# Holding back 4 MB of expert weights until the first gathered rows have landed

### What is the reference?

```python
def hier_moe(h, w_rg, b_rg, w_re, b_re, w_eg, w_eu, w_ed):
    ...
        lg = (t @ w_rg).astype(F32) + b_rg.astype(F32)
        pg = jax.nn.softmax(lg, axis=-1)
        oh_g = jax.nn.one_hot(jnp.argmax(lg, axis=-1), N_GROUPS, dtype=F32)
        p_top = jnp.sum(pg * oh_g, axis=-1)
        le = jnp.einsum('td,gde->tge', t, w_re).astype(F32) + b_re.astype(F32)
        le_sel = jnp.einsum('tge,tg->te', le, oh_g)
        top_v, top_i = lax.top_k(le_sel, TOP_K_IN_GROUP)
        w2 = jax.nn.softmax(top_v, axis=-1) * p_top[:, None]
        in_group = jnp.sum(jax.nn.one_hot(top_i, N_EXP_PER_GROUP, dtype=F32) * w2[..., None], axis=1)
        gate = (oh_g[:, :, None] * in_group[:, None, :]).reshape(-1, N_EXPERTS)
        hid = jax.nn.silu(jnp.einsum('td,edf->tef', t, w_eg)) * jnp.einsum('td,edf->tef', t, w_eu)
        return jnp.einsum('tef,efd->td', hid * gate[..., None].astype(hid.dtype), w_ed)
```

### Which lines change?

SyncE asks for the gate and up weights of pair 2's first expert as before. Then it waits until both first gathers (pairs 0 and 1) have landed, and only then asks for the gate and up weights of the second expert (2 MB) and the down weights of both (1 MB each). Nothing else is changed; each of the loads has the same size, buffer and semaphore.

```diff
         ex.load_gate_up(sp, 1, pair_ids(1), ex.gate_up_in[1], (0,))
         ex.load_down(sp, 1, pair_ids(1), ex.down_in[1])
-        ex.load_gate_up(sp, 2, pair_ids(2), ex.gate_up_in[2])
+        ex.load_gate_up(sp, 2, pair_ids(2), ex.gate_up_in[2], (0,))
+        for k in range(2):
+            sp.wait_ge(self.m.rows_gathered[k], 16)
+        ex.load_gate_up(sp, 2, pair_ids(2), ex.gate_up_in[2], (1,))
         ex.load_down(sp, 2, pair_ids(2), ex.down_in[2], (0,))
         sp.wait_ge(self.consts_read, 1)
         ex.load_down(sp, 2, pair_ids(2), ex.down_in[2], (1,))
```

### Where does the old version spend its time?

One profiled execution on the slowest core, in us unless ns is written; L12 is line 12 of the kernel. 1 busy time (PEld: TensorE's weight loads), 2 busy tenths in 40 slices (PEclk: granted clock), 3 DMA queues, 4 the chain that ended last, 5 costly groups with the idle time before them and its releaser, 6 DMA issues. The chain is left out here.

```text
span 1033.7 us, 14414 instructions
## 1 busy us (share of the span) xinstructions
PE 880.6 (85%) x5730; PEld 626.4 (61%) x5730; DVE 523.9 (51%) x876; ACT 354.3 (34%) x652; POOL 135.3 (13%) x154
## 2 busy tenths in 40 slices
PE   8999999998888876999998688699858997887880
PEld 6888888876665555887787566588724442323230
DVE  4587349926656664546555564452553442313234
ACT  5433314425465554645543244343211110100010
POOL 2000007830000000006023000000001111101000
PEclk9999999999999996999999699889869998988995
DMA  8221031557987749115141364645479999999938
GB/s 285 82 82 49 33 119 30 197 167 276 338 292 277 286 157 365 41 60 185 31 157 57 122 239 168 208 172 204 186 298 401 422 420 421 420 421 421 420 162 282
DMA packets 73239, 231.35 MB, mean 224 GB/s; under 512 B 22352, under 2 KB 23120, under 8 KB 58704
## 3 DMA queue, kind: packets, MB, share of 16 engines
q1 hardware_dynamic: 64048, 219.81, 56.0%
q0 software_dynamic: 4608, 9.45, 2.4%
q10 hardware_dynamic: 4512, 1.12, 0.5%
HBM read 218.94 MB, written 18.74 MB: 230 GB/s over the span
## 5 line engine op out<-in xcount | busy, mean ns | idle before, releaser
L2488 PE MATMUL bank<-gate_up,slot_rows_t 128*64 128x512 f32 x512 | 125.4, 646 | 27.1 <-DMA gate_up<-w_exp_up 24.6
L2488 PEld LDWEIGHTS bank<-gate_up,slot_rows_t 128*64 128x64 f32 x512 | 41.6, 148 | 108.6 <-issue 76.1
L403 PE MATMUL bank<-in_wh,in_hth 128*128 128x512 f32 x224 | 89.7, 401 | 2.2 <-DVE in_htl L323 2.2
L405 PE MATMUL bank<-in_wh,in_htl 128*128 128x512 f32 x224 | 88.0, 393 | 0.0
L404 PE MATMUL bank<-in_wl,in_hth 128*128 128x512 f32 x224 | 87.9, 392 | 0.0
L2716 DVE TENSOR_TENSOR slot_rows_t<-bank,g_moe 128x512 f32<-128x512 f32 x28 | 18.0, 686 | 130.6 <-PE bank L2482 130.6
L1417 PE MATMUL bank<-mid_wh,mid_hth 128*128 128x512 f32 x160 | 63.7, 398 | 5.5 <-DVE mid_wl L1583 5.5
L2502 PE MATMUL bank<-down,hidden_t 128*64 128x512 f32 x256 | 58.5, 597 | 8.4 <-issue 7.3
L1418 PE MATMUL bank<-mid_wl,mid_hth 128*128 128x512 f32 x160 | 63.0, 394 | 0.0
L2663 ACT ACTIVATE swish<-bank 128x256 f32<-128x256 f32 x16 | 6.2, 385 | 141.1 <-PE bank L2488 141.1
L1420 PE MATMUL bank<-mid_wh,mid_htl 128*128 128x512 f32 x128 | 50.4, 394 | 0.0
(11 more groups left out here) (375 smaller groups left out, 1875.3 us busy)
## 6 DMA issues: line engine op xcount, KB each, us to landing
gate_up<-w_exp_gate SPq DMA_DIRECT2D x32, 1024.0 KB, 21.1
gate_up<-w_exp_up SPq DMA_DIRECT2D x32, 1024.0 KB, 24.1
down<-w_exp_down SPq DMA_DIRECT2D x32, 1024.0 KB, 22.7
in_w<-w_in SPq DMA_DIRECT2D x6, 2048.0 KB, 8.2
k_part<-cache_win_k SPq DMA_DIRECT2D x24, 512.0 KB, 5.4
v_part<-cache_win_v SPq DMA_DIRECT2D x24, 512.0 KB, 5.6
k_part<-cache_win_k SPq DMA_DIRECT2D x8, 1024.0 KB, 10.4
v_part<-cache_win_v SPq DMA_DIRECT2D x8, 1024.0 KB, 8.5
```

Source lines behind the costliest of these rows:

```text
L403: pe.matmul(o, hi, wh[b % 2][:, c, :], start=(c == 0), stop=False)
L405: last = pe.matmul(o, lo, wh[b % 2][:, c, :], start=False, stop=(c == C8 - 1))
L2488: last = pe.matmul(bank[64 * h:64 * h + 64, :], B.xt[k % 2][:, c, 64 * h:64 * h + 64], B.gu[k % 3][h][:, :, c, :], start=(c == 0), stop=(c ...
```

### What were the times without the change?

| | |
|---|---|
| time, median of 3 | 1031.24 us (1028.89 to 1033.05) |
| profiled execution | 1035.82 us, span in the profile 1033.7 us |
| mean granted TensorE clock | 0.935 |
| TensorE, VectorE, ScalarE, GpSimd busy | 85%, 51%, 34%, 13% |
| moved by DMA | 231.35 MB, mean 224 GB/s |
| chain that ended last | SyncE's queue 12% of the span, PE 7%, DMA 6% |

### What was predicted before the run?

The prediction took the kernel to be bound by the stream of expert weights from about 740 us on; pair 3 asked for 3.3 us sooner gave 1031.2 - 3.3 = 1027.9 us, range 1024.5 to 1031.5.

### Did it help?

The kernel needs nearly the same time, 0.29% less.

| | before | after |
|---|---|---|
| median of 20 runs each | 1032.03 us (1028.69 to 1037.64) | 1030.16 us (1025.44 to 1034.09) |
| ratio to the kernel before | | 0.9971, 95% interval 0.9958 to 0.9984 |
| profiled execution, span | 1033.7 us | 1031.5 us |

What follows compares the result with a forecast made beforehand.

Steps and rivals of the forecast that it cites:

- The weight stream sets the end, so only idle time of the DMA engines counts: From about 740 us on: expert weights stream at about 420 GB/s nearly without a break; only changed DMA idle time moves the end.
- The gather would take 5.3 us on a nearly empty queue, 3.3 us less than before: First gather, started at 753.1 us: estimated 5.3 us instead of 8.63, so rows 0 land about 758.5, not 761.8.
- The floor: First gather: an indirect transfer of the same size on idle queues took 4.84 us.
- the 0.5 allowed for it: First gather: the rest of the backlog raises the 4.84 us of idle queues to an estimated 5.3 us.
- The first product follows the landing by an unchanged 12.8 us and releases pair 3: After rows 0 land: products follow 12.8 us later as before; pair 3 is asked for at about 771.2, 3.3 us sooner.
- The DMA engines stood idle once, from 770 to 776 us: Kernel before: the only idle time, after pair 2's loads and before the first gate/up product frees the buffers for pair 3.
- The new idle time would take the place of the old one, and the four held MB would end about as pair 3's bytes begin: Idle at about 757 to 761 us replaces the old gap; the fourth held MB ends near 772; nothing else moves.
- Strongest way to slower: a gather that hardly gets faster: Both gathers land only at 763 to 765, the delayed 4 MB end at 778, idle times add: about 1037 us; slower 0.07.

### Why was the prediction right?

Forecast were 1027.9 us, 3.3 us less than the 1031.24 us of the three first runs, and most of the chance lay on a change within 0.5%. Measured were a median of 1030.16 us against 1032.03 over 20 runs each, and a ratio of 0.9971 (0.9958 to 0.9984), which is 3.0 us. **The main cause is the landing of the first gather.** With 4 MB held back it took 4.90 us from issue to landing and not 8.63; the first gate/up product ended that much sooner, pair 3's weights were asked for 31.7 us after the routing's first load and not 35.3, and the weight stream ended 3.7 us sooner in the profiled execution. With the same loads held only until the row numbers were known, so that they filled the queue again as the gather was issued, the gather took 8.58 us and the ratio was 1.0002 (0.9990 to 1.0013).

Point by point:

- *The weight stream sets the end, so only idle time of the DMA engines counts.* Right, and shown in both directions: with 4 MB held back 1.51 MB more had been moved in the first 52 us of the stage, and 3.0 us were gained. With eight MB held back the gather was fastest of all (3.91 us) and pair 3 was asked for at 30.96 us, yet the kernel took 4.4 us more than before (ratio 1.0043), since 1.92 MB less had been moved in the first 52 us of the stage.
- *The gather would take 5.3 us on a nearly empty queue, 3.3 us less than before.* It took 4.90, 3.7 us less; with the same loads ahead of it, in the kernel where TensorE's start was held, it took 5.2. The floor had been read from the last scatter, 4.84 us with hardly any other traffic; with eight MB held back the gather, with no other traffic at its issue, took 3.91 us. So of the 4.90 about 1.0 us was still the backlog, as I estimate, and the saving over a full queue could be up to 4.7 us. The floor was too high by 0.9 us, and the backlog of some 3 us (below) cost 1.0 and not the 0.5 allowed for it; the step was off by 0.4 us. Nor were the two transfers of one known size: a gather or scatter has 128 slots but moves the filled ones, 0.3 MB on average and not 0.5.
- *The first product follows the landing by an unchanged 12.8 us and releases pair 3.* Right: from TensorE's start on the landed rows to pair 3's request it took 12.85 us (760.71 to 773.56), against 12.74 before (761.80 to 774.54). With TensorE's start held for 7.3 us behind a gather of 5.2 us, the request slipped by 7.2 us against the changed kernel, and the kernel took 3.9 us more than the one before.
- *The DMA engines stood idle once, from 770 to 776 us.* This step failed. They stood idle twice: at 766 to 768 us the rate was already down to 168 GB/s, because the queue ran dry while the last MB of pair 2 waited for the routing's constants (asked for at 765.6). With the change the held loads still fill that time (418 and 442 GB/s at 768 to 770 us, about the same place counted from the routing's first load), which closes this first part.
- *The new idle time would take the place of the old one, and the four held MB would end about as pair 3's bytes begin.* Right in the main, not exact. The new gap is at 760 to 764 us (113 and 102 GB/s), and a remnant of the old one stayed (176 GB/s at 774 to 776). That the forecast had missed the first idle time cost it nothing, which was luck: both kernels ran short of loads just ahead of pair 3's bytes, so the stream gained what pair 3's request gained (3.6 us), wherever the idle time ahead of it lay. The bytes moved in 52 us rose by 1.51 MB, which is 3.6 us at 420 GB/s.
- *Strongest way to slower: a gather that hardly gets faster.* It didn't happen, as the queue was drained soon enough: the gather was issued 13.9 us after the routing's first load, some 3 us, as I estimate from 357 and then 418 GB/s, before the 6 MB asked for ahead of it were through.

The profiled spans differ by only 2.2 us (1033.7 and 1031.5). Of that, 2.6 us were lost ahead of the change, where the code is the same; 3.7 were gained in the stream, and 1.1 behind the last gate/up product. That last stretch took 44.5 us before, 43.4 after, and 42.8 in the kernel with the loads held only until the row numbers, whose time was that of before; so I take the 1.1 us for scatter and not for an effect. Each trace is a single execution; the ratio of 20 runs, 3.0 us with an interval of 1.7 to 4.3, holds the 3.7.

### What carries over to other kernels?

When a stream of large loads sets the end and a small transfer decides when its next buffers come free, hold back no more bytes than the engines can move between the small transfer's landing and the release that it brings. Four MB nearly filled the 11.6 us from their request to pair 3's here; eight overran them and cost more than the change gained. No amount between was tried. Hold them until the small transfer has landed, not until it is issued, and count idle time as bytes moved in a fixed stretch from a common event, since the start of the stage alone wandered by nearly 5 us (737.0 to 741.9) between profiled executions.

### What did the runs show of the hardware?

- The first gather (128 slots; the first two move some 0.3 MB each, by the 127 GB/s over 2 us and 118 over the next 3 that the engines moved around them with eight MB held back) took 3.91 us from issue to landing with no other traffic at its issue, 4.90 and 5.2 behind the end of a backlog, and 8.63 and 8.58 beside a full stream. The second, issued 1.6 us behind the first, took 10.8 us there, and 4.5 in the kernel after.
- From some 4 MB queued on, the depth of the queue hardly mattered to a gather. Some 4.4 MB were ahead of the gather of 8.63 us, as I estimate (nine loads of 1.05 MB asked for, 5.05 MB moved since the routing's first load). The later gathers took 7.9 to 9.6 us, with medians of 8.3 to 8.5, while a weight load near the end took 27 us to land, which is 11 MB at 420 GB/s. So a gather doesn't wait its turn behind the whole queue. In the Trainium skill, DMA: Bandwidth & Descriptors, section Queues, rings and completion order, each DMA engine takes turns packet by packet between the queues that have work; the trace agrees, in that a gather on GpSimd's queue overtakes megabytes asked for earlier on SyncE's.
- Starting a stream again costs time too: in the kernel after, SyncE asked for the held loads at 761.95 us, and the rate was 102 GB/s at 762 to 764 us and 410 only at 764 to 766.
- In the kernel after, the granted clock was 0.50 (1.2 GHz) from 756 us on, after TensorE had stood idle since about 754, and 1.00 (2.4 GHz) again only from 769, some 5 us into the first product; so that product took 9.27 us against 7.09 for the last one, which ran at 1.00. A faster gather moves this product but doesn't shorten it: before, it took 9.15 us.
